# Three PSUM banks for transposed probabilities and one for the attention output

### What is the reference?

```python
s_c = einsum(qc, kc) * scale;  p_c = masked_softmax(s_c, m_c)      # compressed
imp = ...sum of p_c over the heads of a kv group...;  top_i = top_k(imp, 8)
p_s = masked_softmax(q @ selected keys);  p_w = masked_softmax(q @ window keys)
o   = g0 * p_c @ v_c + g1 * p_s @ v_s + g2 * p_w @ v_w              # 16 heads, 4 kv groups
x   = x + o @ w_o
```

### What does the change do?

The second of the two output banks becomes a third bank for transposed pieces, so that pieces go round three banks and every group's output is in the same bank. Therefore a group's first product waits for the sum of the group just before it, not of the one before that. The compressed probabilities of tiles 0 and 1 are turned at the end of the tile's first group (before: after the fourth unit), and the queries of the next tile move with them. The group of the sample tiles' final output stands before the last group of tile 7 instead of straight after the samples' own group, and is worked at that place.

```diff
+T_BANKS = 3
 def places(i):
     if i == 0:
-        return [(1, ("qt", 1, 0)), (2, ("qt", 1, 1)), (3, ("pct", 0)), (4, ("cmp", 1))]
+        return [(1, ("qt", 1, 0)), (1, ("qt", 1, 1)), (1, ("pct", 0)), (2, ("cmp", 1))]
     if i == 1:
-        return [(1, ("qt", 2, 0)), (2, ("qt", 2, 1)), (3, ("pct", 1)), (4, ("cmp", 2))]
+        return [(1, ("pct", 1)), (2, ("qt", 2, 0)), (3, ("qt", 2, 1)), (4, ("cmp", 2))]
...
-        self.groups.insert(self.groups.index(("s",)) + 1, ("f",))
+        self.groups.insert(self.groups.index(("p", 7, NKV - 1)), ("f",))
...
     def samples_at(self):
-        return self.index[("su", NS - 1, 1)] + 6
+        return self.index[self.last_unit[("p", 7, NKV - 2)]] + 4
...
 def out_of_group(st, group, key):
     if key[0] == "p":
-        return st.aux[:, group % 2, :]
+        return st.aux[:, 0, :]
...
 def bank_free(st, eng, plan, group):
-    if group >= 2:
-        key = plan.groups[group - 2]
+    if group >= 1:
+        key = plan.groups[group - 1]
...
-            if pc >= 2:
-                pe.wait_ge(st.pt_taken[pc % 2], pc // 2)
-            bank = st.acc[:, 4 + pc % 2, :]
+            if pc >= T_BANKS:
+                pe.wait_ge(st.pt_taken[pc % T_BANKS], pc // T_BANKS)
+            bank = st.t_banks[pc % T_BANKS]
...
+        st.t_banks = [st.acc[:, 4, :], st.acc[:, 5, :], st.aux[:, 1, :]]
...
-        st.pt_taken = sem_ring("pt_taken", 2)
-        st.pt_hi = sem_ring("pt_hi", 2)
+        st.pt_taken = sem_ring("pt_taken", T_BANKS)
+        st.pt_hi = sem_ring("pt_hi", T_BANKS)
```

More of the change, by code:

```diff
@@ L921, in __init__ @@
                 self.groups.append(self.group_key(it))
-        self.groups.insert(self.groups.index(("s",)) + 1, ("f",))
+        self.groups.insert(self.groups.index(("p", 7, NKV - 1)), ("f",))
         self.group = {g: n for n, g in enumerate(self.groups)}
-        self.highs, n_highs = {}, [0, 0]
+        self.highs, n_highs = {}, [0] * T_BANKS
         for it in self.units:
             for pc in range(self.first[it], self.upto[it]):
-                n_highs[pc % 2] += it[0] == "u"
-                self.highs[pc] = n_highs[pc % 2]
+                n_highs[pc % T_BANKS] += it[0] == "u"
+                self.highs[pc] = n_highs[pc % T_BANKS]
         self.together, self.call = {}, {}
@@ L1008, in out_of_group @@
     if key[0] == "p":
-        return st.aux[:, group % 2, :]
-    return st.aux[:, group % 2, :].rearrange("p (c t) -> p c t", c=KC)
+        return st.aux[:, 0, :]
+    return st.aux[:, 0, :].rearrange("p (c t) -> p c t", c=KC)
 def bank_free(st, eng, plan, group):
-    if group >= 2:
-        key = plan.groups[group - 2]
+    if group >= 1:
+        key = plan.groups[group - 1]
         if key[0] == "p":
@@ L1160, in products @@
             for pc in range(plan.first[x], plan.upto[x]):
-                pe.wait_ge(st.pt_taken[pc % 2], pc // 2 + 1)
+                pe.wait_ge(st.pt_taken[pc % T_BANKS], pc // T_BANKS + 1)
         if it[0] == "u":
@@ L1187, in products @@
                          else st.vcc[:, s % 2, br, j, g * HD:(g + 1) * HD])
-                    ins = pe.matmul(st.aux[32 * g:32 * g + 32, group % 2, s * HD:(s + 1) * HD],
+                    ins = pe.matmul(st.aux[32 * g:32 * g + 32, 0, s * HD:(s + 1) * HD],
                                     pt[0:w, j * P + 32 * g:j * P + 32 * g + 32], v,
@@ L1219, in take_sample_piece @@
     pt_slot_free(eng, st, plan, plan.unit[it])
-    copy(st.ptf[:, slot, 0:2 * P], st.acc[:, 4 + parity, 0:2 * P])
-    copy(st.ptf[0:8, slot, 2 * P:3 * P], st.acc[0:8, 4 + parity, 2 * P:3 * P]).then_inc(st.pt_taken[parity], 1)
+    bank = st.t_banks[pc % T_BANKS]
+    copy(st.ptf[:, slot, 0:2 * P], bank[:, 0:2 * P])
+    copy(st.ptf[0:8, slot, 2 * P:3 * P], bank[0:8, 2 * P:3 * P]).then_inc(st.pt_taken[pc % T_BANKS], 1)
 def pt_high(act, copy, st, plan, it):
@@ L1231, in pt_high @@
         a, w = (pc - plan.first[it]) * 512, len(plan.pieces[pc]) * P
-        copy(st.pt[0][:, plan.slot(it), a:a + w], st.acc[:, 4 + pc % 2, 0:w]).then_inc(st.pt_hi[pc % 2], 1)
+        copy(st.pt[0][:, plan.slot(it), a:a + w], st.t_banks[pc % T_BANKS][:, 0:w]).then_inc(st.pt_hi[pc % T_BANKS], 1)
 def pt_low(dve, st, plan, it):
@@ L1239, in pt_low @@
     for pc in range(plan.first[it], plan.upto[it]):
-        dve.wait_ge(st.pt_hi[pc % 2], plan.highs[pc])
+        dve.wait_ge(st.pt_hi[pc % T_BANKS], plan.highs[pc])
         a, w = (pc - plan.first[it]) * 512, len(plan.pieces[pc]) * P
-        dve.tensor_tensor(st.pt[1][:, plan.slot(it), a:a + w], st.acc[:, 4 + pc % 2, 0:w],
+        dve.tensor_tensor(st.pt[1][:, plan.slot(it), a:a + w], st.t_banks[pc % T_BANKS][:, 0:w],
                           st.pt[0][:, plan.slot(it), a:a + w].bitcast(F32), ALU.subtract).then_inc(
-            st.pt_taken[pc % 2], 1)
+            st.pt_taken[pc % T_BANKS], 1)
 def act_attention(act, st, plan):
@@ L1308, in act_attention @@
                     act.wait_ge(st.o_sum, p_group - 1)
-                copy(st.osum[HD:P, group % 2, :], st.aux[0:HD, group % 2, :]).then_inc(st.o_half, 1)
+                copy(st.osum[HD:P, group % 2, :], st.aux[0:HD, 0, :]).then_inc(st.o_half, 1)
             else:
                 act.wait_ge(st.pv_done, plan.call[plan.last_unit[key]] + 1)
-                copy(st.osm[:, :], st.aux[:, group % 2, :]).then_inc(st.o_small, 1)
+                copy(st.osm[:, :], st.aux[:, 0, :]).then_inc(st.o_small, 1)
         if n == plan.samples_at():
@@ L1587, in dve_attention @@
             dve.wait_ge(st.o_half, i * NKV + g + 1)
-            low = st.aux[HD:P, group % 2, :].rearrange("p (c e t) -> p e c t", e=2, t=P)
+            low = st.aux[HD:P, 0, :].rearrange("p (c e t) -> p e c t", e=2, t=P)
             high = st.osum[HD:P, group % 2, :].rearrange("p (c e t) -> p e c t", e=2, t=P)
```

### Where does the old version spend its time?

One profiled execution on the slowest core, in us unless ns is written; L12 is line 12 of the kernel. 1 busy time (PEld: TensorE's weight loads), 2 busy tenths in 40 slices (PEclk: granted clock), 3 DMA queues, 4 the chain that ended last, 5 costly groups with the idle time before them and its releaser, 6 DMA issues.

```text
span 3209.0 us, 47136 instructions
## 1 busy us (share of the span) xinstructions
PE 3019.6 (94%) x19259; PEld 2864.6 (89%) x19259; DVE 1362.1 (42%) x1996; ACT 881.4 (27%) x1636; POOL 474.3 (15%) x428
## 2 busy tenths in 40 slices
PE   7999999999999999979888888889899999999999
PEld 7999989999999998979777667766798999999999
DVE  6233252333322341557456677673524223323232
ACT  3001131111111121332355556562503111111111
POOL 3122310000000040000244333341231000000000
PEclk9999999999999999989789999997899999999999
DMA  3111111111111113310100000003021111111112
GB/s 120 42 46 39 46 33 46 46 45 40 46 39 46 39 40 106 125 42 30 52 1 1 1 1 1 1 21 88 14 108 40 40 46 46 39 46 39 46 45 76
DMA packets 52573, 142.01 MB, mean 44 GB/s; under 512 B 8602, under 2 KB 23834, under 8 KB 50970
## 3 DMA queue, kind: packets, MB, share of 16 engines
q1 hardware_dynamic: 52442, 140.22, 13.4%
HBM read 125.53 MB, written 18.73 MB: 45 GB/s over the span
## 4 chain that ended last, share of the span: by engine, by line
PE 81%; DVE 10%; ACT 5%; issue 3%; POOL 1%; DMA 1%; SPq 0%; ACTq 0%; DVEq 0%; POOLq 0%
PE acc L114 61%; PE acc L541 7%; PE acc L1115 3%; PE aux L1175 3%; DVE nmax L1578 2%; ACT p L1299 2%; DVE pt_l L1242 1%; PE aux L1188 1%; DVE hlo L175 1%; ACT pt_h L1249 1%; PE acc L1080 1%; POOL p L1367 1%; PE acc L1081 1%; PE aux L1125 1%; DVE hidlo L441 1%
## 5 line engine op out<-in xcount | busy, mean ns | idle before, releaser
L114 PE MATMUL acc<-hhi,whi 128*128 128x364 f32 x2496 | 556.2, 332 | 37.4 <-DVE hlo L175 18.0
L114 PE MATMUL acc<-hlo,whi 128*128 128x364 f32 x2496 | 555.4, 331 | 0.0
L114 PE MATMUL acc<-hhi,wlo 128*128 128x364 f32 x2496 | 555.1, 331 | 0.0
L114 PEld LDWEIGHTS acc<-hhi,whi 128*128 128x128 f32 x2496 | 436.8, 190 | 42.1 <-issue 18.3
L96 ACT ACTIVATE whi<-raw 128x1024 fp32r<-128x1024 f32 x168 | 177.2, 1055 | 1006.7 <-PE acc L114 998.6
L114 PEld LDWEIGHTS acc<-hhi,wlo 128*128 128x128 f32 x2496 | 437.7, 190 | 0.0
L114 PEld LDWEIGHTS acc<-hlo,whi 128*128 128x128 f32 x2496 | 436.9, 190 | 0.0
L449 DVE TENSOR_TENSOR x<-acc,x 128x1092 f32<-128x1092 f32 x128 | 165.9, 1296 | 477.3 <-PE acc L114 477.3
L114 PE MATMUL acc<-hidhi,whi 128*128 128x364 f32 x1536 | 343.8, 332 | 6.5 <-DVE hidlo L441 6.5
L114 PE MATMUL acc<-hidlo,whi 128*128 128x364 f32 x1536 | 340.3, 330 | 0.0
L114 PE MATMUL acc<-hidhi,wlo 128*128 128x364 f32 x1536 | 339.1, 329 | 0.0
(11 more groups left out here) (205 smaller groups left out, 4076.0 us busy)
## 6 DMA issues: line engine op xcount, KB each, us to landing
raw<-in_w_units_dram SPq DMA_DIRECT2D x168, 512.0 KB, 3.6
rraw<-in_w_rows_dram SPq DMA_DIRECT2D x10, 1024.0 KB, 4.9
x<-in_xT_dram SPq DMA_DIRECT2D x8, 546.0 KB, 8.2
x_spill<-x SPq DMA_DIRECT2D x1, 4368.0 KB, 16.9
x<-x_spill SPq DMA_DIRECT2D x8, 546.0 KB, 4.5
out_yT_dram<-x SPq DMA_DIRECT2D x8, 546.0 KB
cc<-in_cmp_pool_dram SPq DMA_DIRECT2D x16, 256.0 KB, 2.7
out_s_win_dram<-in_cache_win_dram SPq DMA_DIRECT2D x1, 3968.0 KB
```

The costliest lines, as they stand in the source:

```text
L114: ins = pe.matmul(st.acc[:, 3 * m_set + n, 0:PIECE], w[:, slot, c:c + P], h[:, k, n * PIECE:(n + 1) * PIECE], start=(k == 0 and n_pass == ...
```

### How fast was the old version?

| | |
|---|---|
| median of 3 runs | 3207.98 us (3204.21 to 3208.77) |
| the profiled execution | 3211.04 us, span 3209.0 us |
| mean granted TensorE clock | 0.964 |
| PE busy | 3019.6 us (94%) |
| DVE busy | 1362.1 us (42%) |
| ACT busy | 881.4 us (27%) |
| POOL busy | 474.3 us (15%) |
| attention | from about 1575 to 2320 us of the span |

### What was predicted before the run?

It took the attention stage to be bound by four engines handing units on in fixed order, none full. Third bank -24 us, output waits +17, pairs +2: -5 us, so 3203 us, range 3180 to 3226.

### Faster or slower?

The kernel now needs 1.8% more time.

The changed kernel takes 3264.08 us (median of 4, 3259.66 to 3269.39) against 3208.38 us (median of 4) for the kernel before: 1.0176 times, 95% interval 1.0158 to 1.0194, so 56 us slower. The forecast was 3203 us, from 3180 to 3226.

A forecast was written before the change was run, and what follows sets the result against it.

The forecast's parts named there:

- The price of the shared output bank: Tiles 0 to 3: next group's first product waits for the former output's sum; ten changes at 2.3 us, 17 us lost.
- slack: At the ten changes of group in tiles 0 to 3: takes 6 of the 23 us of waiting.
- The pairs in tiles 4 to 7: Tiles from 4 on: products issued in pairs, one step later, should lose little, 2 us in all.
- The samples: No term of their own; the stages on either side of the long tiles' stretch were to gain 4 us.
- What the third bank gives: Transposes' waits for the subtraction: 60% of 32.4 us saved from tile four on, some 20 us, plus 4 us either side.
- the danger that the waiting moves to the products for the subtraction: Products take over that wait: only 8 us return, all 23 are paid, 3226 us; slower by over 0.2% had 0.28.

### Why was the forecast wrong?

The forecast was 5 us faster; the kernel became 56 us slower. The main cause is the wait for the single output bank. With one output bank and two for pieces the kernel took 1.0196 of the time before, with the same order of items and two of each 1.0021; and with ScalarE's copy and VectorE's sum of the output moved to the front of their step, and nothing else changed, the kernel with three banks and one took 0.9950. TensorE's waits for that sum went from none to 65.7 us in 27 waits, and to 6.6 us with the sum first.

**The price of the shared output bank.** The forecast counted ten changes of group in tiles 0 to 3 at 2.3 us, less 6 us for slack: 17 us. This term failed in its price. TensorE waited at 14 changes there, 49.1 us, and by the end of tile 3 the kernel was 37.5 us behind (7.3 us of that came with the new order alone). The count was good: at the ten changes with no other item in between TensorE waited 37.4 us, 3.7 us each, and from sum to sum, beside the kernel with the same order and two output banks, the intervals behind them grew by 36.8 us together. So no slack took any of it there. The other four changes have an item in between; they waited 11.6 us, and their intervals did not grow (-1.4 us together). The 2.3 us had been read at a change of this second kind, the second group of tile 1 in the trace before. The wait came there (2.75 us) and cost nothing: to the next sum it is 14.2 us with one output bank and with two. At a change with no item between, the copy that the sum needs is queued on ScalarE behind two copies of pieces (0.60 and 0.38 us) and the newest unit's exponentials (0.58 and 0.59 us, two here, four in tiles 0 and 1 where a unit has four heads), and these behind a maximum of 0.96 us. One such change took TensorE 3.44 us.

**The pairs in tiles 4 to 7.** The forecast gave 2 us for them, since their products come one step later. TensorE waited 16.7 us there, in 13 waits of 1.3 us. Taking the second output bank away, with two banks for pieces in both kernels, cost 6.1 us in these tiles. With the third bank the waits of 32.9 us at the transposes went, and still these tiles ended no faster: 377.1 us against 375.9 with the new order and two banks of each.

**The samples.** The forecast put nothing for them beyond a small gain. The samples and the last two groups took 145.4 us in place of 131.3, and 148.1 against 127.4 us in the two kernels that differ in the second output bank alone. Of the 14.1 us, 13.5 us are the same matmuls at a granted clock of 0.66 in place of 0.75.

**What the third bank gives.** The forecast took 24 us for the waits of transposes that go (32.4 us in the long tiles, 45.9 us in all). These waits went, down to 0.8 us in all, and 24 us was about what the bank is worth by itself: with the sum first, three banks for pieces beat two by 0.85%, 27 us. In the kernel as changed it gave 0.2%, within the noise: with one output bank and the sum late, the third bank for pieces took 31 us of waits away, and 8 us of them were waited at the sum and the subtraction and 6.5 us for GpSimd's probabilities; in tiles 4 to 7 the matmuls also took 9 us longer, at a clock of 0.95 in place of 0.97. What each of these costs by itself no run shows. So of the 24 us some 7 us came in the changed kernel. The forecast named the danger that the waiting moves to the products for the subtraction, where it did not come (16.7 to 14.8 us), and not for the output.

**The new order.** The forecast gave it no price. Alone it costs 0.2%, 7 us.

**The clock.** The forecast left TensorE's clock out. Of the 53.7 us by which the span grew, 34.4 us are the same matmuls taking longer: the mean granted clock fell from 0.964 to 0.953. From these means, with the clock at either full or half speed, an estimate of the time at half clock is 2 x 0.036 x 3209 = 231 us before and 2 x 0.047 x 3263 = 307 us after, 76 us more. By the Trainium skill, "TensorE: Matmul & The Clock Gate", section Terms, the penalty is the throttled time times one less the ratio of the clocks; an estimate by it is 38 us, and the trace with 34.4 us is near that. A part of this follows from the waits: with 12 unread transposes put in at 12 changes of group the granted clock from the ninth sum to the last of tile 3 rose from 0.87 to 0.96 and the kernel took 1.0112 in place of 1.0176 of the time before. The other part lies in the samples. Three rows of 3 us from the changed kernel, TensorE's busy time and matmuls second, the clock in the last but two column:

```profile
2222.00:2225.00 3.00, 3.00 (x46) 2.13 (x45) 1.12 (x4) 0.67 (x3) 0.00 (x0) 1.00 0.57 173
2225.00:2228.00 3.00, 1.59 (x18) 1.10 (x18) 1.65 (x6) 1.59 (x5) 0.56 (x1) 0.98 0.52 138
2228.00:2231.00 3.00, 3.00 (x27) 1.71 (x27) 0.67 (x3) 0.00 (x0) 0.56 (x1) 0.50 0.57 131
```

and the same place in the kernel before:

```profile
2185.00:2188.00 3.00, 3.00 (x35) 1.96 (x38) 1.33 (x6) 0.57 (x2) 1.12 (x2) 1.00 0.29 86
2188.00:2191.00 3.00, 3.00 (x45) 1.97 (x35) 0.77 (x3) 0.98 (x4) 0.54 (x1) 1.00 0.54 162
...
2197.00:2200.00 3.00, 1.11 (x16) 0.76 (x20) 0.00 (x0) 0.00 (x0) 0.45 (x1) 1.00 0.71 191
2200.00:2203.00 3.00, 3.00 (x35) 2.01 (x26) 1.29 (x5) 0.57 (x2) 0.56 (x1) 0.62 0.42 129
```

Ahead of the fall stands the stretch in which TensorE was busy 1.59 of 3 us, with its wait of 1.41 us for the sum, and it then does 27 matmuls in 3 us in place of 35 to 45. The kernel before kept the full clock for some 15 us more of the samples; its fall, too, stands behind an idle stretch (busy 1.11 of 3 us), there a wait of 1.89 us for the samples' keys to be loaded. In all five kernels with one output bank the samples and the last two groups took 141.7 to 148.1 us, at a granted clock of 0.65 to 0.69, and in the three with two output banks 127.4 to 134.7 us, at 0.75 to 0.77. That the single short wait sets the clock off is what the order of events suggests, but no run took that one wait away alone, and the kernel with the sum first had no such wait and lost its clock as early; what sets the moment stays open.

On the main point the Trainium skill has a rule, "Perfetto Trace Analysis", section Matmuls: independent groups should rotate through different PSUM banks, so that one is emptied while the next is computed. The pair of kernels with one and two output banks and the sum late agrees, with 1.75%. With the sum first the same pair, two banks for pieces each, differs by 0.3% (1.0035 against 1.0003 of the time before), so how much the rule is worth hangs on how soon the bank is emptied.

### What carries over to other kernels?

When a buffer is taken from one use for another, price the loss by what the work that frees the buffer stands behind on its engine, not by its own length: here 1.5 us of copy and sum made waits of 3.7 us until they were put at the front of their step, and then the same trade gained 0.5%. In a ring of engines a new wait can hide what another wait's removal gives, so the two can't be added: the third bank was worth 27 us with the sum first and 0.2%, within the noise, with the sum late. And idle time on TensorE can be paid twice, once as a wait and once in its clock.

### What was not expected of the hardware?

Work that nobody reads made the kernel faster: 144 extra transposes in the idle places took it from 1.0176 to 1.0112 of the time before. The gain was not where all of them lie: over the first nine sums the granted clock stayed at 0.81 and the times the same, and from there to the end of tile 3 it was 0.96 in place of 0.87. And more than half of what the change cost, 34.4 of 53.7 us of span, is in matmuls that did the same work at a lower granted clock.
